# Layer 2's last two modulation pieces, placed in the attention or between the last expert product and the combine stage

## The chip, the cores and the metric

The kernel runs on 1 core of one Trainium2 chip. The metric is the device time of one execution in microseconds. The core has TensorE (PE in the profile; PEld is its weight load), VectorE (DVE), ScalarE (ACT), GpSimd (POOL) and SyncE (SP); a q behind a name is that engine's sequencer, which also issues DMAs.

## What is computed

Two groups of tokens, 512 of a sample and 128 of a prompt, pass through two layers with the same weights. In each layer a condition vector gives six modulation vectors of 1024 numbers, by which the norms and the two branches are shifted, scaled and gated:

```python
def adaln(cond, w_mod, b_mod):
    m = jax.nn.silu(cond) @ w_mod + b_mod
    return jnp.split(m[:, None, :], 6, axis=-1)
...
    sh1, sc1, ga1, sh2, sc2, ga2 = adaln(c, w_mod[l], b_mod[l])
    p = modulated_norm(xs, g_norm1[l], sh1, sc1) @ w_in[l]
    ...
    xs = xs + ga1 * (jnp.concatenate([out_a, out_b, out_c], axis=-1) @ w_out[l])
    xs = xs + ga2 * hierarchical_moe(modulated_norm(xs, g_norm2[l], sh2, sc2), ...)
y_sample = rmsnorm(xs, g_final)
```

The mixing branch has a convolution, a neighbourhood attention and a gated DeltaNet; the second branch is a mixture of 16 experts, two per token. `ga2`, the gate of the expert sum, is needed only when the experts' outputs are combined, as the last step of the layer.

## The kernel before, in words

Each engine has a program of its own, written out by hand; engines wait for each other on counting semaphores. The layer runs as a chain of stages: modulation and first norm, input product (L847, L848), attention, DeltaNet, output product with the second norm, routing, experts, combine. The order on each engine is the order of the code.

The modulation of one layer, 6144 columns, is cut into 12 pieces of 512 columns; piece n of 24 is numbered through both layers, so pieces 12 to 23 are layer 2's and pieces 22 and 23 hold `ga2` of layer 2. A piece costs: one DMA of 2 MB from `w_mod` into a ring buffer, issued by SyncE (`ring_load`, L582); 8 products on TensorE into a bank of PSUM (`mod_rows`, L800); a copy of that bank into SBUF (`mod_copy` on VectorE, L1905, or a copy on ScalarE, L1825); 4 small products that turn the row into columns (`mod_turn`, L806). When all pieces of the stage are turned, VectorE adds the bias (L2148).

`mods_beside_attention` lists which pieces run in the attention: of layer 2 those from 16 to 23, of which 12 to 15 were made earlier. `ring_table` deals the input chunks, the pieces and the output weights out to three ring buffers in turn; an item waits until the item three before it has been used (`slot_free`). In the experts stage, buffers 0 and 1 hold up-projection weights and buffer 2 the down-projection weights.

The attention is a loop of 18 steps. In step i, TensorE makes the scores of step i+2, turns the probabilities of step i (`turn_probs`, L963), multiplies piece i of the list, turns the piece before it, and on odd steps multiplies the values (L979); at step 8 it also makes a Gram product for the DeltaNet (L1012). VectorE evacuates the scores of step i+1 (L2056 and after, which needs the buffer of step i-1 to be turned), normalises the probabilities of step i (L2075) and copies a piece. ScalarE exponentiates and copies the turned probabilities (L1643). Behind the loop SyncE loads the first diagonal blocks of the DeltaNet, once the last piece of the list is used.

The experts stage is a loop over pairs of blocks of 128 rows (up products L1309, down products L1324). Its length is not known when the program is built: each engine runs 13 rounds, and in a round that is not needed it only raises the semaphores that the round would have raised (on TensorE L1358 to L1362, on ScalarE L1839 to L1844). GpSimd waits for all stores of expert rows and then gathers, for each of 5 blocks of 128 tokens, two blocks of rows (L2573, 512 KB each). VectorE weighs the two rows of a token (`weigh`, L2437 and L2438), TensorE turns the sum (L1391), VectorE adds it to x with the gate (L2456), and at the end of layer 2 TensorE turns x back (L1381), ScalarE takes the norm (L1855 to L1860), VectorE scales (L2444) and SyncE stores (L757).

Of the kernel before, what the change touches and what calls it, by code (L numbers as in the profile page):

```python
# [7 lines left out]
ACT = mybir.ActivationFunctionType  # L8
# [34 lines left out]

NMOD, MOD_FIRST = 12, 4
ROUTER_MODS = (13, 14, 15)


def mods_beside_attention(layer):

    return list(range(MOD_FIRST, ROUTER_MODS[0])) if layer == 0 else list(range(ROUTER_MODS[-1] + 1, 2 * NMOD))  # L50


def ring_table():

    slot, value, before, up_base = {}, {}, {}, []
    count, held = [0, 0, 0], [None, None, None]
    for layer in range(L):
        items = [("in", layer, c) for c in range(7)]
        items += [("mod", n) for n in mods_beside_attention(layer)] + [("out", layer, i) for i in range(2)]
        if layer == 0:  # L60
            items = [("mod", n) for n in range(MOD_FIRST)] + items
        shift = (3 - len(items)) % 3
        for i, item in enumerate(items):
            s = (i + shift) % 3
            count[s] += 16
            slot[item], value[item], before[item] = s, count[s], held[s]
            held[s] = item
        if layer == 0:
            for n, s in zip(ROUTER_MODS, (2, 1, 2)):
                count[s] += 16  # L70
                slot[("mod", n)], value[("mod", n)] = s, count[s]
        up_base.append(list(count))
        held = [("up", layer), ("up", layer), ("down", layer)]
        for s in range(2):
            count[s] += 32 * NPAIR
    return slot, value, before, up_base
PRM_DMAS = 17
ACT_STEPS, DVE_STEPS, POOL_STEPS = 12, 222, 5 * 30
# [99 lines left out]
def build(nc, x_prompt, x_sample, cache_k, cache_v, state, c, c_ctx, w_mod, b_mod, g1, g2, w_in, conv_w,  # L178
# [15 lines left out]
    with ExitStack() as ctx:  # L194
# [77 lines left out]
        def bank(b, n=512):  # L272
            return ps[:, 512 * b:512 * b + n]
# [121 lines left out]
        def tokens(c_):  # L395
# [2 lines left out]


        once = {n: ctx.enter_context(nc.semaphore(n)) for n in  # L400
                ("first_loaded", "x_turned", "cond_ready", "pad_ready", "pads_written", "cst_loaded", "y_turned", "g_loaded",
                 "y_stored", "turns", "cond_turned", "fin_sq", "fin_r", "fin_y", "pe_first")}
        ring_loaded = [ctx.enter_context(nc.semaphore(f"ring_loaded{i}")) for i in range(3)]
        slot_of, loaded_at, held_before, up_base = ring_table()
# [132 lines left out]
        def _(sp):  # L537
# [12 lines left out]
            for l in range(L):  # L550
# [180 lines left out]
                with sp.Fori(1, NPAIR) as pr:  # L731
# [12 lines left out]
                    with sp.Else():  # L744

                        for q in range(2):
# [4 lines left out]
                            sp.wait_ge(xg_loaded[q].sem, xg_loaded[q].at(l, -16) + pr * 16)  # L751
                            sp.sem_inc(xg_loaded[q].sem, 16)

            for c_ in range(NCH):
                sp.wait_ge(once["fin_y"], c_ + 1)
                rows_ = y_sample[0][tokens(c_), :] if c_ < TS // P else y_prompt[0]
                sp.dma_start(rows_, yg[0][c_]).then_inc(once["y_stored"], 16)  # L757
# [4 lines left out]
        def _(pe):  # L762
# [20 lines left out]
            for l in range(L):  # L783
                def need(sig, n):
                    pe.wait_ge(sig.sem, sig.at(l, n))
# [577 lines left out]


                need(xg_copied, NBLK + 2)
                def next_sums(c_):

                    pe.wait_ge(sq_ready.sem, sq_ready.at(l + 1, c_ + 1 if c_ + 1 < NCH else KD))
                    for k in range(KD):
                        ins = mm(ps[:, 2048 + P * c_:2048 + P * (c_ + 1)], ones, yg[0][c_][:, P * k:P * (k + 1)],  # L1370
                                 start=k == 0, stop=k == KD - 1)
                    if c_ + 1 == NCH:
                        ins.then_inc(norm_ss.sem, 1)
# [25 lines left out]
        def _(act):  # L1399
# [45 lines left out]
            for l in range(L):  # L1445
# [389 lines left out]
                with act.Fori(0, NPAIR) as pr:  # L1835
                    with act.If(pr * 2 < in_use):  # L1836
                        pair(pr)
                    with act.Else():
# [3 lines left out]
                        for sig, n in ((sil_ready, 0), (xg_copied, 2), (hid_copied, 0)):  # L1842
                            wait(pr, sig, n, 2)
                            act.sem_inc(sig.sem, 2)  # L1844
                nc.scalar.preload_act_table_set("natural_log_exp_and_others")
                if l + 1 < L:
                    for c_ in range(NCH):
                        need(comb_added, c_ + 1)
                        A_(yg[0][c_].rearrange("p (k n) -> p k n", k=KD), xT[:, :, tokens(c_)], ACT.Square)\
                            .then_inc(sq_ready.sem, 1 if c_ + 1 < NCH else KD + 1 - NCH)  # L1850
# [16 lines left out]
        def _(dve):  # L1867
# [17 lines left out]
            for l in range(L):  # L1885
                n_step = [0]

                def need(sig, n):
                    dve.wait_ge(sig.sem, sig.at(l, n))
# [6 lines left out]
                def step(ins):  # L1896

                    need(dve_step, count(ins))
# [246 lines left out]
                dve.wait_ge(mod_turned, beside[-1] + 1)  # L2145
                if l + 1 < L:
                    V.tensor_copy(mod_next[:, 0:8], ps[:, 2752:2760])
                step(V.tensor_tensor(mod[:, 16:48, :], ps[:, 2688:2752].rearrange("p (j c) -> p j c", c=2),  # L2148
                                     both[:, 16:48].to_broadcast([P, 32, 2]), ALU.add))
                V.scalar_tensor_tensor(A[1], mod[:, 32:40, :], 1.0, both[:, R_G2:R_G2 + KD].to_broadcast([P, KD, 2]),  # L2150
                                       ALU.add, ALU.mult).then_inc(mod2_ready.sem, 1)

# [282 lines left out]
                def weigh(c_):  # L2435
                    need(yg_loaded[c_], 32)
                    step(V.tensor_scalar(yg[0][c_], yg[0][c_], w1_[:, c_:c_ + 1], None, ALU.mult))  # L2437
                    V.scalar_tensor_tensor(yg[0][c_], yg[1][c_], w2_[:, c_:c_ + 1], yg[0][c_], ALU.mult, ALU.add)\  # L2438
                        .then_inc(comb_done.sem, 1)

                def last_norm(c_):
# [2 lines left out]
                    V.scalar_tensor_tensor(yg[0][c_], ps[:, 2048 + 1024 * (c_ % 2):3072 + 1024 * (c_ % 2)], fin_rs[:, c_:c_ + 1],  # L2444
                                           g_row, ALU.mult, ALU.mult).then_inc(once["fin_y"], 1)

                weigh(0)
                for c_ in range(NCH):
                    if c_ + 1 < NCH:
# [154 lines left out]
```

## Time and profile before

| | us |
|---|---|
| median of 3 runs | 1713.59 (1703.67 to 1718.07) |
| the profiled execution | 1713.98 |
| its span | 1712.1 |
| layer 2's attention, steps 0 to 17 | about 1113 to 1192 |
| end of the last expert product | about 1665.8 |
| combine stage of layer 2 | about 1672 to 1709 |

Times in the rows are microseconds from the start of the span. A row of the timeline has the start, the length, the engine, the line, the operation with output and inputs, the number of records, and in brackets the idle time of the engine before it and what ended that. Of a DMA the row shows the issue, not the transfer. A float32 matmul leaves two records.

### The profile page before, as it was taken

The numbers are of one execution on the slowest core, as the hardware profiler recorded it, in microseconds if no ns is written. First come the engines' busy times: TensorE is split into PE (matmuls) and PEld (weight loads), VectorE is DVE, ScalarE is ACT, GpSimd is POOL, SyncE is SP. The second block draws the span as 40 slices with busy tenths as digits, with TensorE's granted clock in tenths as the row PEclk, the third lists the DMA queues.
The fourth block names the chain that finished last, engine by engine and source line by source line (L and its number), as shares of the span: only waits on it lengthen the run. The fifth ranks groups of instructions, "written<-read, shape, count | busy, mean of one in ns | idle before, by whom it ended". The sixth has DMA issues, their size and how long they took to land. (4 is left out here: it accounts for less than half of the span.)

```text
span 1712.1 us, 22739 instructions
## 1 busy us (share of the span) xinstructions
PE 1545.2 (90%) x8581; PEld 972.4 (57%) x8581; DVE 739.5 (43%) x1550; ACT 445.2 (26%) x889; POOL 230.0 (13%) x430
## 2 busy tenths in 40 slices
PE   6899999868889999999589999987788999999994
PEld 3455565557875574455355555645787557445543
DVE  2269733655753150111345983265575325011116
ACT  1311323343322122122141123333432211222212
POOL 0211200024530030000220000002353002000002
PEclk9999999978899999999799999997899998999995
DMA  9359875933134259999441205193233403999964
GB/s 334 131 164 296 257 220 165 343 89 53 28 77 137 99 200 348 374 369 368 162 170 49 91 32 159 54 349 88 39 43 77 138 0 126 379 363 373 359 251 184
DMA packets 122831, 322.63 MB, mean 188 GB/s; under 512 B 19204, under 2 KB 40006, under 8 KB 108918
## 3 DMA queue, kind: packets, MB, share of 16 engines
q1 hardware_dynamic: 90096, 249.19, 43.0%
q0 software_dynamic: 12928, 49.29, 9.1%
q10 hardware_dynamic: 19718, 22.92, 3.8%
q8 instruction: 61, 1.00, 0.2%
q14 instruction: 28, 0.23, 0.1%
HBM read 254.51 MB, written 62.91 MB: 185 GB/s over the span
## 5 line engine op out<-in xcount | busy, mean ns | idle before, releaser
L847 PE MATMUL ps<-hreg,ring 128*128 128x512 f32 x768 | 398.5, 601 | 5.6 <-ACT hreg L1476 5.6
L848 PEld LDWEIGHTS ps<-hreg,ring 128*128 128x128 f32 x768 | 147.1, 192 | 186.2 <-issue 186.2
L1309 PE MATMUL ps<-ring,tok 128*128 128x512 f32 x544 | 236.7, 593 | 4.5 <-ACT tok L1828 4.1
L1309 PEld LDWEIGHTS ps<-ring,tok 128*128 128x128 f32 x544 | 103.1, 190 | 134.8 <-issue 128.7
L848 PE MATMUL ps<-hreg,ring 128*128 128x128 f32 x768 | 148.5, 275 | 0.0
L1324 PE MATMUL ps<-ring,work 128*128 128x512 f32 x272 | 122.4, 592 | 0.0
L847 PEld LDWEIGHTS ps<-hreg,ring 128*128 128x128 f32 x768 | 118.1, 194 | 7.5 <-issue 7.4
L2413 DVE TENSOR_TENSOR work<-work,ps 128x256 f32<-128x256 f32 x34 | 14.3, 422 | 240.5 <-ACT work L1812 240.5
L1961 DVE SCALAR_TENSOR_TENSOR mixA<-cin_reg,small,mixA 128x655 f32<-128x655 f32 x120 | 106.9, 893 | 0.0
L2417 DVE COPY zs<-ps 128x1024 f32<-128x1024 f32 x34 | 41.6, 1225 | 119.9 <-PE ps L1324 119.9
L1975 DVE SCALAR_TENSOR_TENSOR tmp_reg<-mixb_reg,small,tmp_reg 128x642 f32<-128x642 f32 x96 | 84.5, 881 | 0.0
L1324 PEld LDWEIGHTS ps<-ring,work 128*128 128x128 f32 x272 | 49.1, 191 | 48.8 <-issue 48.8
L2573 POOL DMA_INDIRECT hreg<-ys,slots x10 | 12.4, 1244 | 420.2 <-ACTq L1841 417.7
L2525 POOL COPY dsm<-cst 128x128 f32<-128x128 f32 x10 | 3.1, 306 | 463.8 <-DMA ring<-diag_own 463.8
L1529 ACT ACTIVATE mixb_reg<-ps 128x512 f32<-128x512 f32 x24 | 14.3, 598 | 174.0 <-PE ps L848 174.0
L2567 POOL DMA_INDIRECT xs<-dnT,slots x20 | 25.8, 1290 | 246.7 <-issue 125.2
L1230 PE MATMUL ps<-dnT,ring 128*128 128x512 f32 x112 | 57.7, 597 | 0.0
L2262 DVE SCALAR_TENSOR_TENSOR xT<-ps,small,xT 128x512 f32<-128x512 f32 x16 | 12.0, 751 | 102.0 <-PE ps L1231 101.4
L800 PE MATMUL ps<-ring,small 128*32 128x512 f32 x368 | 49.5, 660 | 7.2 <-DMA ring<-in_w_mod 6.1
L1812 ACT ACTIVATE work<-ps 128x256 f32<-128x256 f32 x34 | 13.1, 384 | 160.8 <-PE ps L1309 160.7
L1391 PE MATMUL ps<-cst,hreg 128*128 128x128 f32 x80 | 17.4, 391 | 36.4 <-DVE hreg L2438 36.3
L2533 POOL TENSOR_TENSOR dsm<-dsm 128x120 f32<-128x120 f32 (+4 forms) x150 | 48.4, 322 | 11.8
(394 smaller groups left out, 2510.9 us busy)
## 6 DMA issues: line engine op xcount, KB each, us to landing
ring<-in_w SPq DMA_DIRECT2D x102, 1024.0 KB, 9.2
ring<-in_w_mod SPq DMA_DIRECT2D x23, 2048.0 KB, 11.8
ring<-in_w_in SPq DMA_DIRECT2D x12, 2048.0 KB, 13.8
tok<-xs SPq DMA_DIRECT2D x34, 512.0 KB, 10.5
ys<-zs ACTq DMA_DIRECT2D x34, 512.0 KB, 7.8
xs<-zero POOLq DMA_DIRECT2D x8, 1792.0 KB, 19.7
ys<-zero POOLq DMA_DIRECT2D x8, 1664.0 KB, 18.3
ring<-diag_own SPq DMA_DIRECT2D x80, 128.0 KB, 5.2
```

The lines of the kernel that those rows point to most:

```text
L800: ins = mm(bank(bnk)[32 * j:32 * j + 32], condT[:, k, :], w[:, k, :], start=k < 4, stop=k >= 4)
L847: mm(o[:, 0:TS], lhs(k), rhs(k)[:, 0:TS], start=k == 0, stop=k == nk - 1)
L848: ins = mm(o[:, TS:T], lhs(k), rhs(k)[:, TS:T], start=k == 0, stop=k == nk - 1)
L1230: mm(gslot(gg % 2)[:, 0:TS], lhs, mix(k)[0], start=k == 0, stop=k == KD - 1)
L1309: ins = mm(bank(2 + q), xgT[q][:, k, :], w, start=k == 0, stop=k == KD - 1)
L1324: ins = mm(bank(4 + 2 * q + n), hidT[:, P * f:P * (f + 1)], ring[2][:, 2048 * q + D * f + 512 * n:2048 * q + D * f + 512 * n + 512], start ...
L1391: ins = turn(ps[:, o:o + P], yg[0][c_][:, P * k:P * (k + 1)], ident)
L1961: last[t] = count(V.scalar_tensor_tensor(mixA[:, t, :], src, w, mixA[:, t, :], ALU.mult, ALU.add))
L1975: ins = V.scalar_tensor_tensor(out, src, w, out, ALU.mult, ALU.add)
L2417: V.tensor_copy(ysb[q], ps[:, 2048 + 1024 * q:3072 + 1024 * q]).then_inc(y_out.sem, 1)
L2533: ins = G.tensor_tensor(rest, rest, prod, ALU.subtract)
L2567: G.indirect_dma_start(xs, ix, htok[:, c_, :], None).then_inc(xs_written.sem, 16)
```

## The change

Layer 2's list for the attention ends at piece 21. Pieces 22 and 23 are loaded by SyncE behind the whole experts stage, once all up products are counted as done, into ring buffers 0 and 1; TensorE multiplies and turns them behind its last round; ScalarE makes the copies; VectorE adds the bias and then begins the combine stage. The two ring slots that the list no longer fills shift the rotation of layer 2's loads by one buffer.

```diff
+LAST_MODS = (22, 23)
 def mods_beside_attention(layer):
-    return list(range(MOD_FIRST, ROUTER_MODS[0])) if layer == 0 else list(range(ROUTER_MODS[-1] + 1, 2 * NMOD))
+    return list(range(MOD_FIRST, ROUTER_MODS[0])) if layer == 0 else list(range(ROUTER_MODS[-1] + 1, LAST_MODS[0]))
...
             count[s] += 32 * NPAIR
+            if layer == L - 1:
+                slot[("mod", LAST_MODS[s])], value[("mod", LAST_MODS[s])] = s, count[s] + 16
...
+            slot_free(("up", L - 1))
+            for n in LAST_MODS:
+                router_mod(n, ring[slot_of[("mod", n)]][:, 0:4096])
             for c_ in range(NCH):
                 sp.wait_ge(once["fin_y"], c_ + 1)
...
                 need(xg_copied, NBLK + 2)
+                if l == L - 1:
+                    need(y_out, NBLK)
+                    for i, n in enumerate(LAST_MODS):
+                        mod_rows(n, 4 + i)
+                    for i, n in enumerate(LAST_MODS):
+                        mod_turn(n, later_rows[i], 3072 + 8 * i)
...
+                if l == L - 1:
+                    for i, n in enumerate(LAST_MODS):
+                        act.wait_ge(mod_used, n + 1)
+                        A_(later_rows[i], bank(4 + i), ACT.Copy).then_inc(mod_copied, 1)
...
-                step(V.tensor_tensor(mod[:, 16:48, :], ps[:, 2688:2752].rearrange("p (j c) -> p j c", c=2),
-                                     both[:, 16:48].to_broadcast([P, 32, 2]), ALU.add))
+                nm = 4 * (min(NMOD * (l + 1), LAST_MODS[0]) - NMOD * l)
+                step(V.tensor_tensor(mod[:, 16:nm, :], ps[:, 2688:2688 + 2 * (nm - 16)].rearrange("p (j c) -> p j c", c=2),
+                                     both[:, 16:nm].to_broadcast([P, nm - 16, 2]), ALU.add))
...
+                if l == L - 1:
+                    dve.wait_ge(mod_turned, LAST_MODS[-1] + 1)
+                    V.tensor_tensor(mod[:, 40:48, :], ps[:, 3072:3088].rearrange("p (j c) -> p j c", c=2),
+                                    both[:, 40:48].to_broadcast([P, 8, 2]), ALU.add).then_inc(once["gate_ready"], 1)
+                    dve.wait_ge(once["gate_ready"], 1)
                 weigh(0)
```

On TensorE, in layer 2's attention, this stands from the turn of step 6 to the turn of step 8 before the change (`tok` are the probabilities, `ring` the weights of a piece, `tmp_reg` its row):

```order
L963 MATMUL ps<-cst,tok 128x128 x4
L800 MATMUL ps<-ring,small 32x512 x8
L806 MATMUL ps<-cst,tmp_reg 128x2 x4
L963 MATMUL ps<-cst,tok 128x128 x4
L800 MATMUL ps<-ring,small 32x512 x8
L806 MATMUL ps<-cst,tmp_reg 128x2 x4
L979 MATMUL ps<-hreg,work 64x128 x6
L979 MATMUL ps<-hreg,kvc_v 64x128 x2
L1012 MATMUL ps<-dnT 128x128 x8
L860 MATMUL ps<-work 128x384 x2
L862 MATMUL ps<-tmp_reg,work 128x128 x2
L963 MATMUL ps<-cst,tok 128x128 x4
```

In the changed kernel, where the lines stand 6 lower, the same stretch reads:

```order
L969 MATMUL ps<-cst,tok 128x128 x4
L812 MATMUL ps<-cst,tmp_reg 128x2 x4
L969 MATMUL ps<-cst,tok 128x128 x4
L985 MATMUL ps<-hreg,work 64x128 x6
L985 MATMUL ps<-hreg,kvc_v 64x128 x2
L1018 MATMUL ps<-dnT 128x128 x8
L866 MATMUL ps<-work 128x384 x2
L868 MATMUL ps<-tmp_reg,work 128x128 x2
L969 MATMUL ps<-cst,tok 128x128 x8
```

The products of pieces 22 and 23 and the turn of piece 22 are gone from between these turns, and the turn of piece 23 from behind the last of them, so that the turns of steps 8 and 9 now follow each other.

On SyncE, at the end of the program, these rows of the changed kernel stand between the loop of the experts and the end (`in_w_mod` are the pieces' weights, `up_done` counts up products):

```order
L734 COMPARE_AND_BRANCH
L691 DMA ring<-in_w_mod 128x8x512 [waits up_done]
L691 DMA ring<-in_w_mod 128x8x512
L763 DMA out_y_sample<-hreg 128x1024 [waits fin_y] x4
L763 DMA out_y_prompt<-hreg 128x1024 [waits fin_y]
```

Before the change the output stores follow the branch directly; the two loads with one wait are new.

On VectorE, at the start of layer 2's combine stage, the changed kernel has (`small` holds the modulation, `hreg` and `dnT` the gathered rows):

```order
L2442 COMPARE_AND_BRANCH
L2466 TENSOR_TENSOR small<-ps,small 128x16 [waits mod_turned]
L2454 TENSOR_SCALAR hreg<-hreg,small 128x1024 [waits yg_loaded0,gate_ready]
L2455 SCALAR_TENSOR_TENSOR hreg<-dnT,small,hreg 128x1024 [waits dve_step]
L2454 TENSOR_SCALAR hreg<-hreg,small 128x1024 [waits yg_loaded1]
```

The addition of the bias, with its wait for the turned pieces, is new and stands ahead of the first weighing, which before waited for the gather of block 0 alone.

## Rows read from the trace of the kernel before

**Rows 1.** The page, part 1: busy time, share and instructions of each engine.

```profile
PE 1545.2 (90%) x8581; PEld 972.4 (57%) x8581; DVE 739.5 (43%) x1550; ACT 445.2 (26%) x889; POOL 230.0 (13%) x430
```

**Rows 2.** Timeline of TensorE, layer 2's attention, steps 6 to 9.

```profile
1148.08 1.92 PE L800 MATMUL ps<-ring,small 128*32 128x512 f32 x16
1149.94 1.05 PE L806 MATMUL ps<-cst,tmp_reg 128*128 128x2 f32 x8
1150.85 0.63 PE L963 MATMUL ps<-cst,tok 128*128 128x128 f32 x4
1153.15 3.35 PE L800 MATMUL ps<-ring,small 128*32 128x512 f32 x16 [1.67 <-DMA ring<-in_w_mod]
1156.43 1.27 PE L806 MATMUL ps<-cst,tmp_reg 128*128 128x2 f32 x8
1157.64 0.88 PE L979 MATMUL ps<-hreg,work 128*64 128x128 f32 x12
...
1161.71 0.66 PE L963 MATMUL ps<-cst,tok 128*128 128x128 f32 x4
1163.05 1.05 PE L806 MATMUL ps<-cst,tmp_reg 128*128 128x2 f32 x8 [0.69 <-ACT hreg L1643]
1164.78 0.65 PE L963 MATMUL ps<-cst,tok 128*128 128x128 f32 x4 [0.68 <-DVE tok L2075]
1166.21 0.88 PE L979 MATMUL ps<-hreg,work 128*64 128x128 f32 x12 [0.78 <-ACT hreg L1643]
```

**Rows 3.** Timeline of VectorE, the same stretch.

```profile
1150.04 0.49 DVE L2075 TENSOR_SCALAR tok<-tok,small 128x512 f32<-128x512 f32 x1
...
1153.36 0.49 DVE L2075 TENSOR_SCALAR tok<-tok,small 128x512 f32<-128x512 f32 x1
...
1162.47 0.56 DVE L2056 SCALAR_TENSOR_TENSOR tok<-ps,tok 128x384 f32<-128x384 f32 x1 [4.58 <-PE ps L963]
```

**Rows 4.** Windows: stretch, busy time by engine, granted clock, DMA share, GB/s.

```profile
1128.00:1146.00 18.00, 18.00 (x162) 10.79 (x160) 13.88 (x40) 6.76 (x15) 0.00 (x0) 1.00 1.05 387
1153.00:1157.00 4.00, 3.85 (x19) 1.30 (x20) 1.16 (x5) 1.08 (x3) 0.00 (x0) 0.57 0.02 4
...
1171.00:1176.00 5.00, 4.05 (x26) 3.17 (x28) 1.95 (x7) 1.58 (x4) 4.14 (x12) 0.50 0.67 243
...
1672.00:1680.00 8.00, 0.00 (x0) 0.00 (x0) 1.62 (x2) 1.04 (x1) 6.13 (x7) 0.50 0.74 237
```

**Rows 5.** Line L1362, TensorE's unused rounds, from 1670 to 1672: lengths, first and last start.

```profile
L1362 PEldq EVENT_SEMAPHORE  x4: 51/51/51, 1670.1 to 1670.8; - x4
```

**Rows 6.** Timeline of all engines, combine stage of layer 2.

```profile
1672.04 0.97 POOL L2573 DMA_INDIRECT hreg<-ys,slots  x1 [217.11 <-ACTq L1841]
...
1678.34 0.75 DVE L2437 TENSOR_SCALAR hreg<-hreg,small 128x1024 f32<-128x1024 f32 x1 [11.29 <-DMA dnT<-ys,slots]
...
1680.56 1.94 PE L1391 MATMUL ps<-cst,hreg 128*128 128x128 f32 x8 [14.77 <-DVE hreg L2438]
...
1681.96 0.75 DVE L2437 TENSOR_SCALAR hreg<-hreg,small 128x1024 f32<-128x1024 f32 x1 [1.55 <-DMA dnT<-ys,slots]
...
1709.05 0.33 SPq L757 DMA_DIRECT2D out_y_prompt<-hreg  x1
```

**Rows 7.** Line L582, the load of a piece issued at 1109.7.

```profile
L582 SPq DMA_DIRECT2D ring<-in_w_mod x1: 377/377/377, 1109.7 to 1109.7; - x1
...
DMA to landing us min/median/max: 8.0/8.0/8.0
```

**Rows 8.** DMA queues from 1456 to 1465: packets, MB, share of 16 engines.

```profile
q0 software_dynamic: 576, 2.10, 57.2%
q1 hardware_dynamic: 1333, 1.53, 47.8%
```

**Rows 9.** Line L1825, ScalarE's copy of a piece in layer 1.

```profile
L1825 ACT ACTIVATE tmp_reg<-ps x3: 597/597/597, 620.1 to 624.7; 128x512 f32<-128x512 f32 x3
```

**Rows 10.** Timeline of VectorE, the addition of the bias in layer 2.

```profile
1191.62 0.23 DVE L2148 TENSOR_TENSOR small<-ps,small 128x64 f32<-128x64 f32 x1 [2.04 <-ACT hreg L1643]
```

More of the change, by code:

```diff
@@ L400, in build @@
         once = {n: ctx.enter_context(nc.semaphore(n)) for n in
-                ("first_loaded", "x_turned", "cond_ready", "pad_ready", "pads_written", "cst_loaded", "y_turned", "g_loaded",
+                ("first_loaded", "gate_ready", "x_turned", "cond_ready", "pad_ready", "pads_written", "cst_loaded", "y_turned", "g_loaded",
                  "y_stored", "turns", "cond_turned", "fin_sq", "fin_r", "fin_y", "pe_first")}
```

## The prediction

> **What bounds the kernel now.** I read the page first, then two stages, since the change takes work out of one and puts it into another. TensorE is busy for 90% of the span [rows 1], but that is an average, and neither of the two stages is a stretch of solid products.
>
> Second came the timeline of layer 2's attention, TensorE and VectorE side by side. Its 18 steps are a loop of waits: TensorE turns the probabilities of step i (L963), VectorE then takes the scores of step i+2 into the freed buffer, normalises step i+1 (L2075), and TensorE may turn again. From step 8 to step 9 the turns stand 3.07 us apart, and TensorE sits idle for VectorE in between [rows 2]. Steps 1 to 8 also carry a modulation piece each: 8 products (L800, 16 records in the trace) and a turn (L806). The reader is to see the place between the turns of steps 7 and 8, at 1150.85 and 1161.71: 10.86 us, the longest of the loop. In it TensorE waits 1.67 us for the last piece's weights, multiplies them in 3.28 us and turns the piece before in 1.21 (starts 1153.15, 1156.43, and 1157.64 as the next, by its length less the overlap) [rows 2]. VectorE had normalised step 8 at 1153.36 to 1153.85 and then waited for TensorE [rows 3]. So here, and here alone, the pieces set the pace. The windows say why the weights were late and the products slow: the 16 DMA engines are full with the pieces at 387 GB/s from 1128 to 1146, and the granted clock is 0.57 in 1153 to 1157, after the wait, where a piece at 1148.08 took 1.92 us [rows 2, 4].
>
> Third came the end of the span. The last expert product is followed by sequencer work: each engine counts through the unused rounds of its loop, and TensorE's last four counts end from 1670.1 on [rows 5]. GpSimd starts the gather at 1672.04; VectorE's first weighing starts at 1678.34, when token block 0 has landed; TensorE idles 14.77 us up to 1680.56 [rows 6]. From there VectorE carries the end: but for 1.55 us at block 1 it has little idle until the last store is issued at 1709.05 [rows 6].
>
> **The change part by part.**
>
> *Out of the attention.* Two loads of 2 MB, two times 8 products, two turns of a piece, two copies on VectorE. Piece 23 at step 7 gives 1.67 + 3.28 + 1.21 = 6.16 us back on TensorE (its own products, and the turn of piece 22). What is late next is the copy of the turned probabilities on ScalarE, which the value products need: where no piece stands between, that wait is 0.78 us, as at 1166.21 [rows 2]. So 6.16 - 0.78 = 5.4 us. Piece 22 at step 6 gives nearly nothing: its 1.86 us end with the turn of step 7 at 1150.85, and VectorE's normalising, which that turn needs anyway, ends at 1150.53 [rows 2, 3]: 0.2 us. The turn of piece 23 at step 8 gives nothing: the next turn waits 0.68 us for VectorE behind it [rows 2]. The two VectorE copies stand in VectorE's waits. Sum 5.6 us, all of it on the path, since the end of the attention releases the next stage. From above: 8 us, if the clock also stays up in the half-clock stretch at 1171 to 1176, whose 4.05 us busy would halve [rows 4]. From below: 2.2 us, the two L800 and L806 lengths at full clock (1.92 + 1.05) less 0.78, if TensorE, with less to do, falls to half clock earlier and spends there what the late load cost. I take 5.6.
>
> *Rotation and diagonal blocks.* With six pieces the rotation through three buffers starts one slot later in layer 2; each item still waits for the item three before it, so no wait changes. The first diagonal load waits for the last piece and for VectorE's pick, and comes earlier; GpSimd, which uses it, had time to spare. I cost these at nothing; the cover is the same attention chain, and their worst is inside the bounds above.
>
> *The loads at the end.* SyncE issues them behind one wait, for all expert up-products to be counted. The count is complete only with the last unused round on TensorE, at 1670.1 [rows 5]; behind these loads on SyncE stand only the output stores, which come after the combine. So the issues fall at 1670.2 and 1670.6, while the gather starts at 1672.04. Alone, a piece lands 8.0 us after its issue [rows 7]; 2.1 MB at 387 GB/s are 5.4 of them, so 2.6 us are not data. Alone, the second lands at 1670.2 + 8.0 + 5.4 = 1683.6. That is the lower end. The gather brings 10 blocks of 512 KB, 5.24 MB, at the same time. If it went wholly first, the second piece would land 5.24 MB / 387 GB/s = 13.5 us later, at 1697.1. That is the upper end.
>
> Between them the nearest rows are those of the scatter into the expert slots, which GpSimd issues while SyncE loads weights: in 1456 to 1465 GpSimd's queue took 57.2% and SyncE's 47.8% of the engines and 3.63 MB moved in 9 us [rows 8]. SyncE's part is 47.8/105 = 0.455 of 403 GB/s, 183 GB/s. The loads flow alone from about 1671.6 to 1673.6 (about half of the 2.6 us ahead of the first byte, for both queues): 0.8 MB. The other 3.4 MB take 18.6 us, to 1692.2, and with the rest of the 2.6 us the second piece lands at 1693.4.
>
> The Trainium skill, "DMA: Bandwidth & Descriptors", Queues, rings and completion order, says that a DMA engine takes its queues in turn, a packet from each. In rows 8 a packet is 2.10 MB/576 = 3.6 KB on one queue and 1.53 MB/1333 = 1.15 KB on the other, yet the bytes stand 1.4 to 1, not 3 to 1, so the rows bear out turns but not turns of the packets that the profile counts; by the latter, with 2 KB against 3.6 KB, the second piece would land near 1697, and the sum would be that of the first rival below.
>
> *The work behind the loads.* Piece 22 lands some 12 us ahead of piece 23 and is multiplied beside its load. Behind piece 23: 8 products, 3.35 us at half clock, 1.2 of 2.4 GHz (the granted clock is 0.50 in 1672 to 1680, and TensorE stays mostly idle) [rows 2, 4]; ScalarE's copy of it, 0.60 us [rows 9], beside the turn of piece 22, 1.21; the turn of piece 23, 1.21; VectorE's addition, 0.23 [rows 10], and some 0.3 of handing over. 6.3 us. So the first weighing can start at 1693.4 + 6.3 = 1699.7 in place of 1678.34: 21.4 us later. All that VectorE has left is queued behind that wait; TensorE's turns and ScalarE's norms wait for VectorE. VectorE then finds all gathered blocks landed or nearly so, and its 1.55 us wait at block 1 goes. 21.4 - 1.55 = 19.8 us at the end of the span. Bounds by the two ends of the landing: 10.0 and 23.5.
>
> *Sum.* 19.8 - 5.6 = +14.2 us. The profiled execution took 1713.98 us (span 1712.1); that gives 1728.2. The profiled execution stands 0.4 us above the median of the runs shown, 1713.59, so nothing is corrected.
>
> **The rivals.**
>
> *The gather goes first.* Its packets are larger and GpSimd keeps its queue full. For it: in rows 8 its queue already has the larger part. Against it: there the other queue was never starved. Second piece at 1697.1, first weighing 1703.4, +25.1 - 1.55 - 5.6 = +17.9: 1731.9, slower by 1.05%.
>
> *The loads go at their own pace.* They are in the queue 1.5 us before the gather, and 4 MB deep. For it: GpSimd issues the gather block by block, so its queue is short at first. Against it: rows 8 again. Second piece at 1683.6, first weighing 1689.9, +11.6 - 1.55 - 5.6 = +4.4: 1718.4.
>
> *Not slower: the loads are early enough.* Were SyncE released by the last up-product itself, before 1657, and not by the counting of unused rounds, both pieces would be in the buffers before 1672, all their work would lie in TensorE's 14.77 us gap, and nothing would be added at the end: 1714.0 - 5.6 = 1708.4. The point from which the change gains is a first weighing at most 5.6 + 1.55 = 7.2 us late, that is the second piece landed by 1679.2 and its load issued 4.4 us before 1670.2. Against it: rows 5 show the counts up to 1670.1, and the wait asks for the full number.
>
> **How the numbers follow.** Shared queues 0.60, gather first 0.20, own pace 0.15, early enough 0.05. The predicted time is that of the first, 1728. The range 1716 to 1735 reaches over the second and third with the bounds of the attention's gain on either side (a gain of 8 with the own pace is 1716; a gain of 2.2 with the shared queues is 1731.6, with the gather first 1735.3); the fourth is left out. Faster or slower by 1% is 17 us here, about what a measurement can tell from no change, since the runs shown spread from 1703.67 to 1718.07. Slower by over 1% needs 1731: about a quarter of the first case and over half of the second, 0.30 with some allowance for the runs: 0.32. Faster by over 1% is in none of the cases: 0.02. Within 1%: 0.66.
>
> **What would show it.** In the profile after: the turns of steps 7 and 8 some 5.5 us apart, with no wait for weights between; the two loads issued right after TensorE's last count; the first weighing starting some 21 us later after the gather's start than now, and waiting for TensorE's turn of a piece, not for the gather; the landing of the second load 22 to 24 us after its issue (13 under own pace, 27 under gather first); block 1 of the combine without a wait. Wrong would be: loads issued before TensorE's last count, a combine that still starts with the gather, or an attention that gives less than 2 us or more than 8.

## The result, and the profile after

The changed kernel took 1724.77 us in the median of 9 runs (1721.38 to 1730.65), the kernel before 1708.26 in 9 runs on the same chip (1703.67 to 1718.07). The ratio is 1.0100, with a 95% interval of 1.0080 to 1.0119: slower by 16.5 us, an interval of 13.7 to 20.3. The forecast was 1728.0 with a range of 1716 to 1735.

TensorE's share over the whole span says nothing of this; it is 90% as in [rows 1]:

```profile
PE 1544.7 (90%) x8581; PEld 971.5 (56%) x8581; DVE 738.8 (43%) x1549; ACT 446.4 (26%) x891; POOL 228.0 (13%) x430
```

The end of the span has the loss. All engines' timeline of the changed kernel from the issue of the two loads to the last store:

```profile
1660.13 1.02 SPq L691 DMA_DIRECT2D ring<-in_w_mod  x2
...
1662.09 0.97 POOL L2595 DMA_INDIRECT hreg<-ys,slots  x1 [217.25 <-ACTq L1853]
...
1669.49 3.64 PE L806 MATMUL ps<-ring,small 128*32 128x512 f32 x16 [13.80 <-DMA ring<-in_w_mod]
...
1673.33 0.94 POOL L2595 DMA_INDIRECT dnT<-ys,slots  x1 [0.30 <-issue]
...
1684.11 3.64 PE L806 MATMUL ps<-ring,small 128*32 128x512 f32 x16 [10.97 <-DMA ring<-in_w_mod]
...
1687.68 3.58 PE L812 MATMUL ps<-cst,tmp_reg 128*128 128x2 f32 x16
...
1691.29 0.17 DVE L2466 TENSOR_TENSOR small<-ps,small 128x16 f32<-128x16 f32 x1 [34.34 <-PE ps L812]
1691.50 0.75 DVE L2454 TENSOR_SCALAR hreg<-hreg,small 128x1024 f32<-128x1024 f32 x1
...
1693.49 0.75 DVE L2454 TENSOR_SCALAR hreg<-hreg,small 128x1024 f32<-128x1024 f32 x1
...
1719.86 0.33 SPq L763 DMA_DIRECT2D out_y_prompt<-hreg  x1
```

The gather starts at 1662.09, and the first weighing (L2454) at 1691.50, 29.41 us later; in [rows 6] it was 6.30. The gather is not what is waited for. VectorE's addition (L2466) ends an idle time of 34.34 us, and the releaser is TensorE's turn (L812). TensorE in turn waited 10.97 us for the second load. Read upwards from the first weighing, the rows are the path: addition, turn, products, load, issue. From there on VectorE finds everything landed: block 1 is weighed at 1693.49 with no idle time in brackets, where [rows 6] had 1.55. From first weighing to last store are 28.36 us in place of 30.71.

Line L691 of the changed kernel, the two loads (DMA time from issue to landing), and its DMA queues from 1662 to 1684:

```profile
L691 SPq DMA_DIRECT2D ring<-in_w_mod x2: 397/487/577, 1660.1 to 1660.6; - x2
...
DMA to landing us min/median/max: 9.2/16.4/23.5
```

```profile
q0 software_dynamic: 1294, 4.75, 55.1%
q1 hardware_dynamic: 2009, 4.05, 48.4%
```

The first load landed 9.2 us after its issue and the second 23.5. These 22 us are not all alike. The gather's first bytes move 4.2 us after its start, at 1666.3, and until then 1.82 MB of the loads go through with the engines to themselves. From 1667 to 1682 both queues have work all the time (columns as in [rows 8]):

```profile
q0 software_dynamic: 1058, 3.88, 66.0%
q1 hardware_dynamic: 1061, 2.14, 37.3%
```

In this stretch as many packets go through on one queue as on the other, and those of GpSimd's queue (q0) are larger: SyncE's queue (q1) moves 2.14 MB in 15 us, 143 GB/s, and GpSimd's 1.8 times as much.

The attention has the gain. TensorE's timeline of layer 2's attention from the turn of piece 21 on, steps 7 to 9, to be held against [rows 2]:

```profile
1147.42 1.05 PE L812 MATMUL ps<-cst,tmp_reg 128*128 128x2 f32 x8 [0.69 <-ACT hreg L1655]
1149.16 0.66 PE L969 MATMUL ps<-cst,tok 128*128 128x128 f32 x4 [0.69 <-DVE tok L2091]
1150.59 1.35 PE L985 MATMUL ps<-hreg,work 128*64 128x128 f32 x12 [0.78 <-ACT hreg L1655]
...
1152.30 2.97 PE L1018 MATMUL ps<-dnT 128*128 128x128 f32 x16
...
1156.27 0.65 PE L969 MATMUL ps<-cst,tok 128*128 128x128 f32 x4
1159.34 0.66 PE L969 MATMUL ps<-cst,tok 128*128 128x128 f32 x4 [2.42 <-DVE tok L2091]
```

The turns of steps 7 and 8 (L969) now stand 7.11 us apart instead of 10.86, with no wait for weights between them. But look at the Gram product (L1018): 2.97 us. In the kernel before it took 2.05 at the same place. The two stretches from turn 7 to turn 8 and from turn 8 to turn 17 in the windows (columns as in [rows 4]) have the granted clock:

```profile
1149.16:1156.27 7.11, 6.33 (x45) 5.29 (x45) 2.70 (x8) 2.97 (x10) 0.00 (x0) 0.76 0.14 47
1156.27:1186.89 30.62, 18.60 (x116) 13.12 (x114) 16.75 (x54) 11.98 (x33) 9.82 (x31) 0.63 0.43 95
```

The granted clock is 0.63 over the nine turns behind step 8, and they take 30.62 us; in the profile before they took 28.76 at a granted clock of 0.77. Turn 7 to turn 17 is 37.73 us against 39.62: between these two profiles, of 3.75 us gained at one place, 1.86 went back behind it. Whether the change or the chance of one execution lowers the clock there, two profiles cannot tell; more profiles of the kernel before, further down, bear on it.

### The profile page after: what moved, and what is told of

The parts are those of the page before. It is cut to its first block and busy times, and to the rows that moved or that the text cites. A ratio compares the mean times of both kernels' runs of the same rounds, so it can differ in the third digit from the quotient of the medians.

```text
span 1723.0 us, 22735 instructions
## 1 busy us (share of the span) xinstructions
PE 1544.7 (90%) x8581; PEld 971.5 (56%) x8581; DVE 738.8 (43%) x1549; ACT 446.4 (26%) x891; POOL 228.0 (13%) x430
## 5 line engine op out<-in xcount | busy, mean ns | idle before, releaser
L2554 POOL TENSOR_TENSOR dsm<-ring,dsm 128x120 f32<-128x120 f32 (+4 forms) x150 | 46.3, 309 | 11.8
```

The lines of the kernel that those rows point to most:

```text
L2554: need(pool_step, counted(G.tensor_tensor(prod, row, have, ALU.mult)))
```

## The experiments

Ratios are to the kernel before, from runs on the same chip.

**The attention's half alone.** The code at the end is left out of the changed kernel.

```diff
-            for n in LAST_MODS:
-                router_mod(n, ring[slot_of[("mod", n)]][:, 0:4096])
...
-                    dve.wait_ge(mod_turned, LAST_MODS[-1] + 1)
```

> The first half of the change alone: pieces 22 and 23 leave the attention and are not made again at the end. Left out of the computation: the gate of layer 2's expert sum, for which layer 1's gate then stands. My theory (the prediction's term for the attention, corrected by the profile after): the turns of steps 7 and 8 stand about 7.1 us apart instead of 10.86, about 2 us of that are lost again in steps 8 to 17, where TensorE runs at half clock earlier, and later stages add little; the total is 2 to 5.6 us less than the kernel before, a ratio of 0.997 to 0.999. Rival: the gain in the attention carries on into the DeltaNet, as the milestones of the two profiles suggest (the last expert up product 10.1 us earlier): 8 to 10 us less, ratio about 0.994. Second rival: the attention gives nothing, ratio 1.000. In any case the combine stage should start its first weighing about 6.3 us after the gather, as in the kernel before.

1703.73 us; ratio 0.9975 (0.9953 to 0.9996), 0.7 to 8 us less. The combine stage is as it was: the first weighing, at 1667.08, comes 6.74 us after the gather's start.

Turns 7 to 8 take 8.08 us here and turns 8 to 17 take 29.77, together 37.85, nearly the changed kernel's 37.73. The total cannot tell 2 us from 6; the turns can. A gain of nothing is just outside the interval, and the first rival's ratio of 0.994 is outside it too.

**The end's half alone.** The kernel before keeps its attention, and makes pieces 22 and 23 a second time at the end.

```diff
+AGAIN = (24, 25)
...
+            slot_free(("up", L - 1))
+            for n in AGAIN:
...
+                    dve.wait_ge(mod_turned, AGAIN[-1] + 1)
```

> The second half of the change alone: the attention keeps all its pieces as before, and pieces 22 and 23 are loaded, multiplied, turned and added a second time behind the last expert product. My theory (tail cost and attention gain simply add): first weighing about 23 us later after the start of the gather than before, some 2.4 us given back at block 1 and behind, total +20 to +21 us against the kernel before, ratio 1.012; second load landing about 23.5 us after its issue. Rival (the late start of the combine stage depends on the shorter attention, for instance by the shifted ring buffers): less than +15 us, ratio below 1.009. The turns of steps 7 and 8 of layer 2's attention should stand about 10.9 us apart again.

1732.56 us; ratio 1.0140 (1.0112 to 1.0168), 19 to 29 us more. The same row pattern stands at the end of an unchanged attention:

```profile
1671.17 1.02 SPq L760 DMA_DIRECT2D ring<-in_w_mod  x2
...
1673.03 0.97 POOL L2596 DMA_INDIRECT hreg<-ys,slots  x1 [218.12 <-ACTq L1855]
...
1695.57 3.64 PE L808 MATMUL ps<-ring,small 128*32 128x512 f32 x16 [10.94 <-DMA ring<-in_w_mod]
...
1701.48 0.75 DVE L2455 TENSOR_SCALAR hreg<-hreg,small 128x1024 f32<-128x1024 f32 x1
```

The first weighing comes 28.45 us after the gather's start, 22.15 later than before the change, and the second load landed 23.9 us after its issue. The cost needs nothing of the shorter attention. The two halves add: 1.40% less 0.25% is 1.15%, inside the interval of the whole change. One thing missed: the turns of steps 7 and 8 stood 9.18 us apart, not 10.9.

**Weighings ahead of the gate.**

```diff
-                    dve.wait_ge(mod_turned, LAST_MODS[-1] + 1)
                 weigh(0)
+                        for w_ in range(1, NCH) if c_ == 0 else ():
+                            weigh(w_)
+                            dve.wait_ge(mod_turned, LAST_MODS[-1] + 1)
```

> The changed kernel with all five weighings of layer 2's combine stage ahead of the wait for the turned pieces and the addition of the bias; only the gated addition to x waits for the gate. My theory (everything VectorE does stands behind that wait; the gate itself still arrives 29 us after the gather's start): the weighings, five times about 2 us, and TensorE's first turn move beside the wait; 6 to 8 us less than the changed kernel, a ratio of about 1.0055 to 1.0065 to the kernel before. Rival (the end is set by ScalarE's norms and the final turns behind the first gated addition, which comes no earlier by the weighings' length): 0 to 3 us less than the changed kernel.

1716.81 us; ratio 1.0059 (1.0035 to 1.0083): 8 us under the changed kernel's median, as expected. VectorE's timeline:

```profile
1684.48 1.28 DVE L2455 SCALAR_TENSOR_TENSOR hreg<-dnT,small,hreg 128x1024 f32<-128x1024 f32 x1
1689.19 0.17 DVE L2471 TENSOR_TENSOR small<-ps,small 128x16 f32<-128x16 f32 x1 [3.42 <-PE ps L812]
...
1697.08 1.28 DVE L2461 SCALAR_TENSOR_TENSOR hreg<-ps,small,mixb_reg 128x1024 f32<-128x1024 f32 x1 [1.77 <-ACT small L1876]
...
1700.34 1.28 DVE L2461 SCALAR_TENSOR_TENSOR hreg<-ps,small,mixb_reg 128x1024 f32<-128x1024 f32 x1
```

All weighings are done by 1685.76, ahead of the gate at 1689.19, 29.86 us after the gather's start at 1659.33; then the first four blocks are scaled 3.26 us apart (L2461), where the first three of the changed kernel are 5.24 apart. So the gate still arrives as late, and what was queued behind its wait on VectorE is worth 7 us by the ratios and 8 by the medians.

**The gather behind the loads.** One wait on GpSimd, for both pieces.

```diff
                 settle(ys_stored[1], 16 * NPAIR)
+                if l == L - 1:
+                    for n in LAST_MODS:
+                        pool.wait_ge(ring_loaded[slot_of[("mod", n)]], loaded_at[("mod", n)])
```

> The changed kernel with one more wait on GpSimd: the gather of layer 2's combine stage starts only when both pieces have landed, so the two loads have the DMA engines to themselves. Theory of shared queues: the second load lands about 13.4 us after its issue (8.0 alone plus 5.4 for the piece ahead of it) instead of 23.5; the gate is ready about 10 us earlier; the gather starts about 12 us later and its first block is there some 6 us after that, so the first weighing comes about 8 to 10 us earlier than in the changed kernel: ratio to the kernel before about 1.004 to 1.005. Rival (the load is slow by itself, whatever runs beside it, and the sharing is no cause): the second load still lands 20 us or more after its issue, and the gather then comes on top: slower than the changed kernel by 5 us or more, ratio above 1.014.

1716.70 us; ratio 1.0055 (1.0032 to 1.0078), 8 us under the changed kernel. The timeline, and line L691:

```profile
1664.83 1.02 SPq L691 DMA_DIRECT2D ring<-in_w_mod  x2
...
1672.70 3.64 PE L806 MATMUL ps<-ring,small 128*32 128x512 f32 x16 [12.30 <-DMA ring<-in_w_mod]
...
1677.98 3.36 PE L806 MATMUL ps<-ring,small 128*32 128x512 f32 x16 [1.64 <-DMA ring<-in_w_mod]
1678.75 0.97 POOL L2598 DMA_INDIRECT hreg<-ys,slots  x1 [229.34 <-DMA ring<-in_w_mod]
...
1683.26 0.18 DVE L2466 TENSOR_TENSOR small<-ps,small 128x16 f32<-128x16 f32 x1 [21.59 <-PE ps L812]
...
1685.36 0.75 DVE L2454 TENSOR_SCALAR hreg<-hreg,small 128x1024 f32<-128x1024 f32 x1 [1.93 <-DMA dnT<-ys,slots]
```

```profile
DMA to landing us min/median/max: 7.7/10.2/12.7
```

The second load landed 12.7 us after its issue instead of 23.5. Making the gather wait for the loads makes the kernel faster, since the gate was the last to come: first weighing 20.53 us after the first load's issue, 31.37 in the changed kernel. This is the test of the shared queues, and the rival of a load slow by itself falls.

**The loads early.** They go behind SyncE's last expert weights, into the room of the rows that the gather brings last, and VectorE adds the bias behind the weighing of block 1.

```diff
-            slot_free(("up", L - 1))
-            for n in LAST_MODS:
-                router_mod(n, ring[slot_of[("mod", n)]][:, 0:4096])
+            for n, to in zip(LAST_MODS, (hreg[:, D:5 * D], dflat[:, D:5 * D])):
+                router_mod(n, to)
...
+                        if l == L - 1 and c_ == 1:
+                            pool.wait_ge(mod_used, LAST_MODS[i] + 1)
```

> The changed kernel with the two loads not in the ring buffers but in the space of the gathered rows of blocks 1 to 4, issued right behind SyncE's last load of expert weights, without the wait for all up products; the gather of block 1 waits for the products of the pieces instead, and the bias is added behind the weighing of block 1. This is the prediction's case of loads that are early enough. My theory (the tail's cost is the late issue of the loads, nothing else): the products (about 3.6 us each) start as soon as TensorE has counted its unused rounds, end some 7.5 us later, the gather of block 1 is held by 0 to 2 us, the first weighing comes 6 to 7 us after the gather's start as before the change; with the attention's 2.0 us the total is -2 to +1 us against the kernel before, ratio 0.998 to 1.001. Rival (products, copies and turns behind the experts at half clock cost the tail much even with the weights there): the gated additions start 5 us or more later than before, ratio 1.003 or more.

1704.49 us; ratio 0.9972 (0.9952 to 0.9991).

```profile
1646.97 0.40 SPq L691 DMA_DIRECT2D hreg<-in_w_mod  x1
...
1647.42 0.58 SPq L691 DMA_DIRECT2D dnT<-in_w_mod  x1
...
1661.78 3.64 PE L807 MATMUL ps<-hreg,small 128*32 128x512 f32 x16 [5.75 <-ACTq L1857]
...
1663.43 0.97 POOL L2598 DMA_INDIRECT hreg<-ys,slots  x1 [218.21 <-ACTq L1854]
...
1665.20 2.53 PE L807 MATMUL ps<-dnT,small 128*32 128x512 f32 x16
...
1667.66 1.95 PE L813 MATMUL ps<-cst,tmp_reg 128*128 128x2 f32 x16
...
1668.04 0.94 POOL L2598 DMA_INDIRECT dnT<-ys,slots  x1 [1.12 <-PE ps L807]
...
1670.28 0.75 DVE L2455 TENSOR_SCALAR hreg<-hreg,small 128x1024 f32<-128x1024 f32 x1 [12.98 <-DMA dnT<-ys,slots]
...
1675.06 0.17 DVE L2471 TENSOR_TENSOR small<-ps,small 128x16 f32<-128x16 f32 x1
```

The loads are issued 16.5 us ahead of the gather instead of 2.0. TensorE's products do not wait for them and start as soon as the counting of unused rounds ends (the releaser is ScalarE's count); the gather of block 1 waits 1.12 us; the first weighing waits for the gather again, 6.85 us after its start. The turns of the pieces (L813) end at 1669.61, ahead of the first weighing at 1670.28, so the later place of the addition is not what removed the loss. The bias is added at 1675.06 with no idle time. From the gather's start to the last store are 36.07 us, 37.01 in the kernel before. The whole loss at the end was the late landing.

The same kernel in a later set of runs:

> The early loads alone once more, on the same chip and beside the same runs of the kernel before as the one with dummy products to step 15, so that the two can be compared. Expected: ratio 0.997 to 0.999, turns 7 to 17 in 37.7 to 37.9 us, first weighing 6.5 to 7 us after the start of the gather. If the first ratio of 0.9972 was chance of the run: 0.999 to 1.001.

1704.32 us; ratio 0.9996 (0.9972 to 1.0021). Turns 7 to 17 took 37.82 us and the first weighing came 6.39 us after the gather's start. This ratio lies where it was expected if the first was chance. So the two sets put the early loads 0.3% and 0.04% under the kernel before, the second with an interval that includes no change, and both put them some 20 us under the changed kernel's median.

**Dummy products in the attention.**

```diff
                     turn_probs(i)
+                    if l == L - 1 and i >= 8:
+                        for _ in range(1 if i % 2 else 4):
+                            mm(bank(7), zero[:, :], cst[:, 0:512], start=True, stop=True)
```

> The changed kernel with dummy products of zeros (4 on even steps, 1 on odd ones, into a bank that nothing reads) behind the turns of steps 8 to 17 of layer 2's attention. It tests why the attention gave 2.0 us and not 5.6 between the turns of steps 7 and 17. Theory of the clock: the stretch is at a granted clock of 0.5 to 0.8 once the pieces are gone, and the loop of waits holds TensorE's own instructions at that clock; with TensorE busy the granted clock of steps 8 to 17 is near 1.0 and those nine turns take 27 to 29 us instead of 30.6 (28.8 in the kernel before), the total 1 to 3 us less than the changed kernel. Rival (VectorE's and ScalarE's lengths set these turns, the clock does not matter): 30.6 us or more, as the dummy products only stand in the way, total the same or up to 3 us more.

1727.35 us; ratio 1.0103 (1.0081 to 1.0125), the changed kernel's time. The windows of turns 8 to 16 and 16 to 17:

```profile
1153.86:1181.01 27.15, 26.92 (x150) 14.83 (x149) 16.04 (x51) 10.78 (x30) 10.27 (x31) 1.00 0.45 103
1181.01:1185.18 4.17, 4.17 (x14) 1.81 (x14) 0.65 (x3) 0.82 (x4) 0.00 (x0) 1.00 0.01 2
```

With TensorE busy the granted clock is 1.00, and turns 8 to 16 take 27.15 us against 28.75 at 0.64 in the changed kernel, although 20 dummy products stand among them. But the four behind turn 16 hold the last turn up: 4.17 us against 1.87. All nine took 31.32, outside the expected 27 to 29; that and the unchanged total are what the rival gave, though for turns 8 to 16 the windows speak for the clock.

Added to the early loads, and then without the products behind turn 16 (`8 <= i < 16`):

> The early loads and the dummy products together: the version that, if both theories hold, beats the kernel before and the changed one. Expected: the sum of the two effects, about 2 to 4 us less than the kernel before, ratio 0.9975 to 0.999. If the dummy products gain nothing: the ratio of the early loads alone, about 0.999.

1708.58 us; ratio 0.9994 (0.9979 to 1.0009): not the sum that was expected.

> The early loads with the dummy products behind the turns of steps 8 to 15 only: the four of step 16 stood in the way of the last turn in the two kernels with dummy products to the end (turns 16 to 17 took 4.17 us instead of 1.87). Theory of the clock: turns 8 to 16 take 27.2 us at a granted clock of 1.00, as with the dummy products to the end, and turns 16 to 17 take 1.9 us or a little less again, so the last turn comes about 1.6 us earlier than with the early loads alone; ratio to the kernel before 0.996 to 0.998. Rival (what the turns gain is lost behind them, in the copies, the sums of the values and the start of the DeltaNet, or the dummy products cost the DeltaNet its clock): the ratio of the early loads alone or above, 0.997 to 1.000.

1704.05 us; ratio 0.9974 (0.9955 to 0.9993). The windows as above:

```profile
1164.07:1191.23 27.16, 26.93 (x151) 14.84 (x149) 16.29 (x51) 10.80 (x30) 9.93 (x31) 1.00 0.45 103
1191.23:1192.60 1.37, 0.81 (x6) 0.43 (x7) 0.65 (x3) 0.82 (x4) 0.00 (x0) 1.00 0.00 0
```

Turns 8 to 17 take 28.53 us in place of 30.62: the clock theory holds for these turns. But in this execution the step ahead of them, from turn 7 to turn 8, took 8.04 us and not 7.11. From turn 7 to turn 17 it is 36.57 us against 37.82 with the early loads alone in the same set, a gain of 1.2 us. The totals, 1704.05 against 1704.32, do not show it, and their intervals are too wide to tell 1.2 us from nothing.

**The kernel before, again.**

> The kernel before, once more, as a third profile with eight pieces in layer 2's attention and as a measure of how far two profiles of one kernel differ. Ratio 1.000 within 0.3%. Theory of the attention's gain of 2.0 us between the turns of steps 7 and 17: this profile shows 39.6 to 39.9 us there again, as the two with eight pieces (the six without pieces 22 and 23 show 37.7 to 37.9). Rival (the 2.0 us are chance of the clock): some value between 37 and 40.5. The DeltaNet, from the last output row of the attention to the first expert products, is expected to differ by up to 9 us between profiles of one kernel, as its length varied from 444 to 453 us over the profiles so far without regard to the change.

1709.61 us; ratio 1.0008 (0.9986 to 1.0030). (The expectation counts six profiles without the pieces, of which there were four then, and its 444 to 453 us reach to the experts' last up products, not the first.) TensorE's timeline from the turn of step 7 on, and the windows from turn 7 to 8 and from 8 to 17:

```profile
1147.14 0.63 PE L963 MATMUL ps<-cst,tok 128*128 128x128 f32 x4
1147.85 1.92 PE L800 MATMUL ps<-ring,small 128*32 128x512 f32 x16
...
1151.71 2.05 PE L1012 MATMUL ps<-dnT 128*128 128x128 f32 x16
```

```profile
1147.14:1154.76 7.62, 7.54 (x70) 5.26 (x69) 3.57 (x10) 2.80 (x8) 0.00 (x0) 1.00 0.12 36
1154.76:1185.74 30.98, 19.88 (x125) 14.25 (x123) 16.89 (x54) 12.06 (x33) 9.78 (x31) 0.62 0.43 96
```

This is the place on which the prediction's largest saving stood [rows 2], in the same kernel. Here piece 23's weights are there, its products take 1.92 us at full clock, and the turns stand 7.62 us apart, not 10.86. Turns 7 to 17 took 38.60, so the rival was right that this number varies.

Behind step 8 the granted clock is 0.62 and the nine turns take 30.98 us, with all eight pieces in the loop; with the end's half alone, which has them too, it is 0.65 and 30.69 us. So the low clock that the changed kernel shows there (0.63, 30.62 us) also comes without the change, and the 28.76 us of the first profile were the exception of the three. In the nine profiles without dummy products behind step 8, turns 8 to 16 go with the granted clock, pieces or not: 28.75 to 29.10 us at 0.63 to 0.66, 27.81 and 27.89 at 0.71, 26.89 at 0.79.

## Why the prediction held, and where it did not

*The mechanism at the end held.* The loads were issued with TensorE's last round of counts, shared the DMA engines with the gather, and the combine stage waited for the turn of a piece: the case of shared queues. Two of the rivals' conditions were made on purpose: a load with the engines to itself landed after 12.7 us (13 was written for own pace), and loads issued early enough left nothing of the loss at the end.

*Its terms.* The landing after the gather's start was 21.97 us (predicted 21.4), and that the two are so near is luck: two errors cancelled. The prediction took its share of the engines from the whole window of [rows 8], but for some three of those nine microseconds SyncE's queue flowed nearly alone. Where both queues had work, from 1457 to 1462, the kernel before shows:

```profile
q0 software_dynamic: 442, 1.63, 79.4%
q1 hardware_dynamic: 434, 0.44, 24.8%
```

As many packets went through on one queue as on the other, and the bytes stand 3.7 to 1, not 1.4 to 1. In the changed kernel, from 1667 to 1682, it was 1058 packets against 1061 and 1.8 to 1 in bytes. The Trainium skill, "DMA: Bandwidth & Descriptors", Queues, rings and completion order, has an engine take its queues in turn, a packet from each. Both traces agree with that, also in the packets that the profile counts, which the prediction had set aside. So while they shared, the loads had 143 GB/s and not 183. Against that, sharing began later than was written: the loads flowed alone up to 4.2 us after the gather's start, not 1.6, and had 1.82 MB through by then, not 0.8. In the four profiles with late loads queued ahead of the gather its first bytes came 4.1 to 4.2 us after its start, in the other eight 1.6; why is not known.

The work behind the landing was 7.44 us, not 6.3: the two turns of pieces took 3.58 us together where the prediction had 1.21 for each, and the products 3.64, not 3.35. The prediction had read these lengths at a granted clock of 0.57 [rows 4]; here it was 0.50. The later part of the stage gave back 2.35 us, not 1.55. Sum 23.1 - 2.35 = 20.8, against 19.8.

*The step that failed: "6.16 - 0.78 = 5.4 us" for piece 23 in the attention.* It took one execution's longest turn as the kernel's. Three executions with all eight pieces have 10.86, 9.18 and 7.62 us between turns 7 and 8, as the last weights come late or not and the products meet half clock or not. And it left the rest of that step at full clock: without the pieces the turns were to stand 5.5 us apart, and they stood 7.1 to 8.1 us apart, at a granted clock of 0.60 to 0.76 where the three with the pieces have 0.84 to 1.00. From turn 7 to turn 17 the three took 39.62, 39.87 and 38.60, the six executions without the pieces or dummy products 37.73 to 37.85. That is a gain of 1.6 us in the mean, 0.8 to 2.1; with 0.27 us in steps 2 to 7 (22.44 to 22.17 us, predicted 0.2) 1.9, where 5.6 was forecast, 2.2 was the lower bound, and less than 2 was to be a sign of being wrong. The reason named for that bound, half clock reached earlier, is what the windows show for the step from turn 7 to turn 8. Behind step 8 the profiles show no such part of the change: the clock there is 0.62 to 0.77 with the pieces and 0.63 to 0.70 without.

*What stays open.* The measured terms give 20.8 - 1.9 = 18.9 us, and the change cost 16.5, with 18.9 inside its interval of 13.7 to 20.3; the attention's half alone gave 0.7 to 8. Whether some 2 us more were saved elsewhere is open. The stretch from the last of the DeltaNet's turns at L1146 to the experts' last up products (L1309) took 449.7, 453.4 and 445.5 us in the three profiles with all pieces, and 444.2 to 448.5 in those without: it overlaps, and whether the change has a part in it was not tried.

*The base.* The forecast of 1728.0 stood on a profiled execution of 1713.98, 5.7 us above the median of the 9 runs before, and on a change taken 2.3 us too small (14.2 against 16.5). The two partly cancelled, which left the forecast 3.2 us above the measured time. That the change itself came so near is luck too: its two terms together were 4.7 us too low (5.6 for 1.9 in the attention, 19.8 for 20.8 at the end), and the 2.4 us that no term explains took half of that back.

## What to carry to other kernels

Work taken from a busy stage and put into an idle gap is only free if its data can be there when the gap opens: look at what the load's issue waits for, and what else is on the DMA engines then. Put a wait at the place of the first use, not at the head of everything that an engine still has to do. A saving read from the longest turn of a loop needs a second execution of the unchanged kernel, and the clock at which the rest of that turn will run. A share of the DMA engines is read only from a stretch in which both queues have work all the time.

## What was not expected of the hardware

The first two turns of the attention took either 7.9 us at a granted clock of 1.00 (the kernel before, and four others) or 9.4 to 9.5 at 0.82 (the changed kernel, and six others, the kernel before again among them), regardless of the change: 1.5 us of chance in a stage whose change was to be read to 2. And giving TensorE more to do, products of zeros, made the turns of steps 8 to 16 shorter: 27.16 us at 1.00 against 28.75 at 0.64 in the changed kernel. Two queues that both had work got as many packets each, not as many bytes: 1058 against 1061 while the bytes stood 1.8 to 1.
